# Input projections in steps of 512 moving columns, one tile of tokens to a PSUM bank, the three pairs of tiles one weight step apart

## The chip, the cores and the metric

One Trainium2 chip, one of its cores. The metric is the device time of one execution in microseconds (us). TensorE is PE in the rows, VectorE is DVE, ScalarE is ACT, GpSimd is POOL and SyncE, which issues the loads here, is SP.

## What is computed

Two layers of a hybrid backbone over 512 latent tokens and 256 context tokens of width 1024, all in float32. Each layer normalises and modulates its tokens, projects them with one matrix of 1024 x 4096 into eight parts of 512 columns, runs attention and retention heads on the parts, projects out, and ends in a mixture of experts. The change touches only the input projection and what takes its results out of PSUM:

```python
h = _modulate(x, norm_mix_w, sh_a, sc_a)
hc = _modulate(ctx, norm_mix_w, sh_ac, sc_ac)
qa, ka, va, qb, kb, vb, gfw, gbw = jnp.split(h @ w_in, splits, axis=-1)
na[0] = _rmsnorm(na[0], na_q_norm)     # parts 0 and 1, by heads of 64
na[1] = _rmsnorm(na[1], na_k_norm)
qb, kb = _axial_rope(qb), _axial_rope(kb)   # parts 3 and 4, latents only
# parts 6 and 7 are gates and go through silu; the context goes through the same projection
```

In the second and last layer the context needs only parts 1, 2, 4 and 5.

## The kernel before

**Products.** A float32 product is made of three products of a reduced form (fp32r): the high part of the tokens times the high part of the weights, the low part of the tokens times the high of the weights, and the high times the low. ScalarE writes the high part of each piece of weights (`high_w`, L1283), VectorE the low part (`low_wc`, L1765). The tokens are turned on TensorE eight blocks at a time (`turn_h`, L934), and both parts of them are taken out of PSUM by `evac_h` (ScalarE, L1276) and `low_h` (VectorE, L1759).

**Steps and slots.** The 768 tokens are six tiles of 128, or three pairs. The weights come in 32 steps `w` a layer, four to each of the eight parts. A step is 512 KB: four blocks of 128 rows by 256 columns. `proj_slots` lists the slots: one slot is one step on one pair of tiles, 2 tiles x 4 blocks x 3 products = 24 matmuls of 256 moving columns (L978). A pair's results fill one bank of PSUM, 256 columns for each of its two tiles; a bank is complete after two steps, and six banks are in use (`proj_bank`). Layer 0 has 96 slots, layer 1 has 80, since parts 0, 3, 6 and 7 have only two pairs there. After the first steps all pairs use a step in turn before the next step begins.

**Weights.** There are three buffers of weights. SP loads step w when the last slot of step w-3 is done (`load_w`, L519). The split of step w is queued on ScalarE and VectorE two slots after that one (`split_at`), behind what those engines have in their order until then.

**Results.** Each complete bank is a unit. Parts 0 and 1 (`norm`): ScalarE squares it (L1350), VectorE sums by heads, GpSimd takes the inverse root (L754), and VectorE multiplies twice into a row buffer (`norm_back`, L1825 and L1828). Parts 3 and 4 (`rope`): seven instructions of VectorE (L1843 to L1852). The rows are then turned by four transposes on TensorE (`turn`, L954) through bank 6 and taken out by ScalarE (L1329). Parts 2 and 5 are copied, the gates take a tanh on ScalarE and a multiply on VectorE.

**Beside it.** Between slots TensorE computes the modulation vectors in pieces (`ada_piece`, L914), one every second slot from slot 10 (`PIECES_AT`); their 1 MB each is loaded by SP (L503) into two buffers, and SP's list `todo`, sorted by slot, sets the order of these loads against those of the weights. At the start of a layer the rows of tokens come one tile after another out of a chain of VectorE and GpSimd (L1751, L733), and the first slots are placed between the turns of the tiles.

Of the kernel before, what the change touches and what calls it, by code (L numbers as in the profile page):

```python
# [23 lines left out]
P = 128  # L24
# [27 lines left out]
PIECES_AT = 10  # L52
TURNS_AT = 6
# [25 lines left out]
def build(nc, A):  # L79
    stack = ExitStack()  # L80
    with stack:
# [84 lines left out]
        wc = [area(i * 8 * K, (4, HC)) for i in range(3)]  # L166
        wc_lo = [split(f"wc_lo{i}", arena_at + 4 * i * 8 * K, [4, HC]) for i in range(3)]
        wc_hi = [split(f"wc_hi{i}", arena_at + 4 * (i * 8 + 4) * K, [4, HC]) for i in range(3)]
# [216 lines left out]
        def split_at(l):  # L385

            return {step_end(l, w - 3) + 2: w for w in range(3, N_STEPS)}

        def turns_at(l):

            with_row = [n for n, u in enumerate(proj_units(l)) if needs_row(u)]
            return {max(proj_units(l)[n][3] + 2, TURNS_AT + m): n for m, n in enumerate(with_row)}

        def proj_units(l):

            return [(w // 4, p, w // 2 % 2, s) for s, (w, p) in enumerate(proj_slots(l)) if w % 2]

        def unit_at(l):

            return {u[3]: n for n, u in enumerate(proj_units(l))}  # L400

        def proj_bank(u):

            return PS[3 * u[2] + u[1]]

        def last_in_bank(l, w, p):

            return max([n for n, u in enumerate(proj_units(l)) if u[1] == p and u[2] == w // 2 % 2
                        and 4 * u[0] + 2 * u[2] + 1 < w], default=None)
# [20 lines left out]
        def after_slot(l, s):  # L430

            p = (s - PIECES_AT) // 2 + ada_start(l)
            return p if s >= PIECES_AT and s % 2 == 0 and p < len(ada_pieces(l)) else None

        def piece_slot(l, p):
            return PIECES_AT + 2 * (p - ada_start(l))
# [32 lines left out]
        def latents_done(l, c):  # L469

            return max(s for s, (w, p) in enumerate(proj_slots(l)) if w // 4 == c and p < 2)
# [18 lines left out]
        def _(sp):  # L490
# [69 lines left out]
            for l in range(DEPTH):  # L560
# [19 lines left out]
                todo += [(end[19] + 6, "bias_first", 0)]  # L580
                todo += [(latents_done(l, c) + 2, "rows_out", c) for c in (5, 6)]
                todo += [(latents_done(l, c) + 6, "rows_in", c) for c in (5, 6)]
# [3 lines left out]
                def rows_out(c):  # L586

                    last = max(n for n, u in enumerate(units) if u[0] == c and u[1] < 2)
# [310 lines left out]
        def _(pe):  # L899
            for l in range(DEPTH):  # L900
# [45 lines left out]
                def turn(n):  # L946
# [4 lines left out]
                    for i in range(4):  # L951
                        f, tile = divmod(i, 2)
                        o = tile * HC + f * P
                        mm = pe.transpose(PS[6][:, i * P:(i + 1) * P], rowbuf[m % 2][:, o:o + P], ident[:, :])  # L954
# [4 lines left out]
                for s, (w, p) in enumerate(slots):  # L959
# [12 lines left out]
                    bank = PS[3 * (w // 2 % 2) + p]  # L972
                    for tile in range(2):
                        t = 2 * p + tile
                        for k in range(4):
                            kk = 4 * (w % 2) + k
                            for i, (x, y) in enumerate(((h_hi, wc_hi), (h_lo, wc_hi), (h_hi, wc_lo))):
                                mm = pe.matmul(bank[:, tile * HC:(tile + 1) * HC], x[:, kk, t * P:(t + 1) * P],  # L978
                                               y[w % 3][:, k, :], start=(kk == 0 and i == 0 and tile == 0),
                                               stop=(kk == KD - 1 and i == 2), skip_group_check=True)  # L980
# [7 lines left out]
                    if s in (0, 1, 3, 4):  # L988
                        turn_h({0: 2, 1: 3, 3: 4, 4: 5}[s])
# [277 lines left out]
        def _(act_e):  # L1267
# [40 lines left out]
            for l in range(DEPTH):  # L1308
# [9 lines left out]
                def evac_row(n):  # L1318
                    c, p, half, _ = units[n]
# [3 lines left out]
                    out = dst[:, 2 * half:2 * half + 2, 2 * p * P:(2 * p + 2) * P]  # L1323
                    src = PS[6][:, :].rearrange("p (a b) -> p a b", a=2)
                    if c in (3, 4) and 2 * p < LAT:
                        out = dst[:, 2 * half:2 * half + 2, 0:SEQ]\
                            .rearrange("p a (r c) -> p a c r", r=ROWS)[:, :, 2 * p * QBLK:(2 * p + 2) * QBLK, :]
                        src = PS[6][:, :].rearrange("p (a c r) -> p a c r", a=2, r=ROWS)
# [3 lines left out]
                for s in range(len(slots) + 2):  # L1332
                    if s in at:
                        n = at[s]
                        c, p, half, _ = units[n]
                        kind = KIND[c]
                        bank = proj_bank(units[n])
                        two = bank[:, :].rearrange("p (a b) -> p a b", a=2)
                        cols = slice(half * HC, (half + 1) * HC)
# [11 lines left out]
                        elif kind == "v":  # L1351
                            act_e.activation({2: va, 5: vb}[c][:, 2 * p:2 * p + 2, cols], two, ACT.Copy)\
                                .then_inc(S(l, "act_rel"), 1)
                        elif kind == "gate":
                            act_e.activation({6: gf, 7: gb}[c][:, 2 * p:2 * p + 2, cols], two, ACT.Tanh, scale=0.5)\
# [3 lines left out]
                    if s in (3, 4):  # L1359
                        evac_h(l, s + 1)  # L1360
# [229 lines left out]
        def _(dve):  # L1590
# [200 lines left out]
            for l in range(DEPTH):  # L1791
# [39 lines left out]
                def rope(n):  # L1831
                    _, p, _, slot = units[n]
                    t = 2 * p
# [3 lines left out]
                    if t >= LAT:  # L1837
# [3 lines left out]
                    v = bank[:, :].rearrange("p (t h a b) -> p t h a b", t=2, h=2, a=4)  # L1841
                    q = sqbuf[n % 2].rearrange("p (t h a b) -> p t h a b", t=2, h=2, a=4)
                    link(dve.tensor_tensor(row.rearrange("p (t h d) -> p t h d", t=2, h=2),  # L1843
                                           bank[:, :].rearrange("p (t h d) -> p t h d", t=2, h=2),
                                           cosF[:, t:t + 2, :].unsqueeze(2).broadcast_to([P, 2, 2, RD]), ALU.mult))
                    sn = sinF[:, t:t + 2, :].rearrange("p t (a b) -> p t a b", a=2)
                    for ax in range(2):
                        s2 = sn[:, :, ax:ax + 1, :].broadcast_to([P, 2, 2, 32])
                        link(dve.tensor_tensor(q[:, :, :, 2 * ax, :], v[:, :, :, 2 * ax + 1, :], s2, ALU.mult))
                        link(dve.tensor_tensor(q[:, :, :, 2 * ax + 1, :], v[:, :, :, 2 * ax, :], s2, ALU.mult))  # L1850
# [19 lines left out]
                for s in range(len(slots) + 1):  # L1870
# [13 lines left out]
                    if kind == "gate":  # L1884
                        c, p, half, _ = units[at[s]]
# [338 lines left out]
```

## Time and profile before

| | |
|---|---|
| median of 3 runs | 2461.91 us (2460.16 to 2466.33) |
| profiled execution | 2461.66 us |
| its span, first to last instruction | 2459.8 us |
| mean granted TensorE clock | 0.940 of full speed |
| TensorE busy | 2185.3 us, 89% of the span |
| projections, layer 0 | 55.8 us to 388.4 us of the span |
| projections, layer 1 | 1328.2 us to 1611.0 us |

The profile times every instruction of one execution. Its chain of work that ended last goes back from the last instruction to whatever released each step, and so says which engine sets the time at each place. A matmul's duration in it holds its latency; what a stream of matmuls costs is the distance between their starts. "Granted clock" 1.00 is TensorE at 2.4 GHz, 0.50 is 1.2 GHz.

### The profile page before, as it was taken

Reading aid. Unit: us, or ns where it says so; the run is one execution under the profiler, and the core shown is the slowest. Engines: PE = TensorE matmul, PEld = TensorE weight load, DVE = VectorE, ACT = ScalarE, POOL = GpSimd, SP = SyncE. Lnnn points to the kernel's source line nnn. Section 1 sums busy time; section 2 is a strip of 40 time slices with the busy share of each in tenths; the row PEclk is TensorE's granted clock in tenths of the full one; section 3 lists DMA queues with packets and bytes.
Section 4 is the critical chain, followed back from the end, with each engine's and each line's share of the span. In section 5 each row is a group of like instructions: output and inputs, shape, how many; then the busy total and the mean of one; then the engine's idle time right before and its main releaser. Section 6 shows DMA issues by size and latency. Waiting matters only on the chain.

```text
span 2459.8 us, 37702 instructions
## 1 busy us (share of the span) xinstructions
PE 2185.3 (89%) x12824; PEld 1804.7 (73%) x12824; DVE 1562.8 (64%) x2276; ACT 1350.4 (55%) x1947; POOL 819.3 (33%) x636
## 2 busy tenths in 40 slices
PE   3899998889499999999962999998859999999994
PEld 1888997764378888888852889977448888888883
DVE  2433324543578888888858424255358888888885
ACT  1221224651178888888853222255128888888883
POOL 2210003450044444544525100044114445445451
PEclk6999999999689999999986999999959999999997
DMA  7265343121489999999933452432269999999983
GB/s 292 103 210 193 121 126 99 54 64 40 200 314 369 370 366 359 365 361 371 367 123 142 159 204 93 149 106 74 73 235 341 354 362 362 355 360 357 355 340 126
DMA packets 120522, 579.10 MB, mean 235 GB/s; under 512 B 23664, under 2 KB 25456, under 8 KB 97904
## 3 DMA queue, kind: packets, MB, share of 16 engines
q1 hardware_dynamic: 100848, 556.82, 61.0%
q0 software_dynamic: 19584, 21.03, 2.5%
q8 instruction: 62, 1.02, 0.2%
q14 instruction: 28, 0.23, 0.0%
HBM read 575.67 MB, written 50.86 MB: 255 GB/s over the span
## 4 chain that ended last, share of the span: by engine, by line
PE 81%; DVE 8%; POOL 3%; DMA 2%; ACT 2%; issue 2%; POOLq 1%; SPq 0%; ACTq 0%; DVEq 0%
PE PS L1223 43%; PE PS L978 20%; PE PS L1131 4%; PE PS L1250 2%; PE PS L914 2%; PE PS L1204 1%; PE PS L1007 1%; PE PS L1022 1%; PE PS L1041 1%; DVE arena L2112 1%; DVE arena L1751 1%; PE PS L1157 1%; DMA arena<-in_ada_w 1%; POOLq L358 1%; PE PS L954 1%
## 5 line engine op out<-in xcount | busy, mean ns | idle before, releaser
L1548 ACT ACTIVATE w_hi<-arena 128x1024 fp32r<-128x1024 f32 x768 | 800.5, 1062 | 109.4 <-PE PS L1223 102.6
L2082 DVE TENSOR_TENSOR w_lo<-arena,w_hi 128x1024 fp32r<-128x1024 f32 x640 | 800.2, 1307 | 26.3 <-ACT w_hi L1548 20.5
L978 PE MATMUL PS<-wc_hi,h_hi 128*128 128x256 f32 x1408 | 411.8, 292 | 27.7 <-DVE h_lo L1759 22.6
L978 PE MATMUL PS<-wc_hi,h_lo 128*128 128x256 f32 x1408 | 403.1, 286 | 0.0
L978 PE MATMUL PS<-wc_lo,h_hi 128*128 128x256 f32 x1408 | 403.1, 286 | 0.0
L885 POOL TENSOR_TENSOR w_lo<-arena,w_hi 128x1024 fp32r<-128x1024 f32 x128 | 347.0, 2711 | 116.0 <-ACT w_hi L1548 116.0
L1223 PE MATMUL PS<-w_hi,x_hi 128*128 128x512 f32 x1024 | 318.1, 392 | 4.3 <-ACT w_hi L1548 4.3
L978 PEld LDWEIGHTS PS<-wc_hi,h_hi 128*128 128x128 f32 x1408 | 274.9, 195 | 62.6 <-issue 62.6
L1223 PE MATMUL PS<-w_lo,x_hi 128*128 128x512 f32 x1024 | 317.6, 391 | 0.0
L1223 PE MATMUL PS<-w_hi,x_lo 128*128 128x512 f32 x1024 | 317.0, 391 | 0.0
L978 PEld LDWEIGHTS PS<-wc_hi,h_lo 128*128 128x128 f32 x1408 | 275.5, 196 | 0.0
L978 PEld LDWEIGHTS PS<-wc_lo,h_hi 128*128 128x128 f32 x1408 | 274.9, 195 | 0.0
L1223 PEld LDWEIGHTS PS<-w_hi,x_hi 128*128 128x128 f32 x1024 | 193.6, 189 | 45.3 <-ACT w_hi L1548 5.1
L1223 PEld LDWEIGHTS PS<-w_hi,x_lo 128*128 128x128 f32 x1024 | 193.6, 189 | 40.6
L1223 PEld LDWEIGHTS PS<-w_lo,x_hi 128*128 128x128 f32 x1024 | 193.3, 189 | 40.4
L1765 DVE TENSOR_TENSOR wc_lo<-arena,wc_hi 128x1024 fp32r<-128x1024 f32 x64 | 79.3, 1240 | 219.3 <-ACT wc_hi L1283 219.3
L859 POOL COPY tabs<-tabs 128x1 int32 (+1 forms) x68 | 48.8, 718 | 376.1 <-ACT arena L1533 365.3
L1223 PE MATMUL PS<-w_hi,a_hi 128*128 128x512 f32 x512 | 165.3, 404 | 0.0
L1223 PE MATMUL PS<-w_lo,a_hi 128*128 128x512 f32 x512 | 158.8, 391 | 0.0
L1223 PE MATMUL PS<-w_hi,a_lo 128*128 128x512 f32 x512 | 158.4, 391 | 0.0
L1283 ACT ACTIVATE wc_hi<-arena 128x1024 fp32r<-128x1024 f32 x64 | 67.4, 1055 | 108.8 <-DMA arena<-in_w_in 108.8
L1223 PEld LDWEIGHTS PS<-w_lo,a_hi 128*128 128x128 f32 x512 | 96.0, 188 | 21.3 <-DVE w_lo L2082 0.2
(214 smaller groups left out, 3005.5 us busy)
## 6 DMA issues: line engine op xcount, KB each, us to landing
arena<-in_exp_w_gate SPq DMA_DIRECT2D x64, 2048.0 KB, 10.3
arena<-in_exp_w_up SPq DMA_DIRECT2D x64, 2048.0 KB, 9.9
arena<-in_exp_w_down SPq DMA_DIRECT2D x64, 2048.0 KB, 8.8
arena<-in_w_in SPq DMA_DIRECT2D x64, 512.0 KB, 3.8
arena<-in_ada_w SPq DMA_DIRECT2D x20, 1024.0 KB, 4.9
bc<-in_ada_w SPq DMA_DIRECT2D x20, 1024.0 KB, 4.8
arena<-y_d SPq DMA_DIRECT2D x20, 512.0 KB, 8.8
arena<-in_ada_w SPq DMA_DIRECT2D x4, 2048.0 KB, 14.3
```

Of the source, the lines that this page charges most:

```text
L358: eng.drain().then_inc(met, 1)
L859: pool.tensor_copy(y_idx[s], y_place[:, column]).then_inc(S(l, "y_idx_cp"), 1)
L885: pool.tensor_tensor(w_lo[u % N_W][:, :, :], raw(s, u), w_hi[u % N_W][:, :, :].bitcast(F32), ALU.subtract).then_inc(S(l, "wlo_pool"), 1)
L914: mm = pe.matmul(PS[7][32 * j:32 * j + 32, :], sc32[:, k, :], w[:, j, :], start=(k == 0), stop=(k == KD - 1), skip_group_check=True)
L978: mm = pe.matmul(bank[:, tile * HC:(tile + 1) * HC], x[:, kk, t * P:(t + 1) * P], y[w % 3][:, k, :], start=(kk == 0 and i == 0 and tile == 0),
L1131: mm = pe.matmul(PS[OUT_BANKS[(c * nt + t) % N_OUT]][:, :], (mixT_na, mixT)[k // 4][:, k % 4, t * P:(t + 1) * P], (wo0, wo1)[c][:, k, :], ...
L1223: mm = pe.matmul(banks[k][:, :], x[k], w[u % N_W][:, k, :], start=start and i == 0 and (k == 0 or not one), stop=stop and i == 2 and (k == ...
L1250: mm = pe.transpose(PS[4 + 3 * half][:, f % 2 * P:(f % 2 + 1) * P], act[:, f * P:(f + 1) * P], ident[:, :])
L1283: act_e.activation(wc_hi[w % 3][:, :, :], wc[w % 3], ACT.Copy).then_inc(S(l, "wch_ready"), 1)
L1548: act_e.activation(w_hi[u % N_W][:, :, :], raw(s, u), ACT.Copy).then_inc(S(l, "whi_ready"), 1)
L1765: dve.tensor_tensor(wc_lo[w % 3][:, :, :], wc[w % 3], wc_hi[w % 3][:, :, :].bitcast(F32), ALU.subtract)\
L2082: dve.tensor_tensor(dst, src, hi.bitcast(F32), ALU.subtract).then_inc(S(l, ready), 1)
```

## The change

A weight step becomes two blocks of 128 rows by 512 columns, again 512 KB and again four steps to a part. A slot is one step on one tile: 2 blocks x 3 products = 6 matmuls of 512 moving columns, which read their columns as two runs of 256. There are twice as many slots (192 and 160) of a quarter of the matmuls each. A tile has its own bank for all eight parts, and a unit is complete after four steps; the numbers of units, of their instructions and of turns are as before. The pairs are one step apart: while pair 0 is at step w, pair 1 is at w-1 and pair 2 at w-2, so that a part is complete at different times for different pairs. All slot numbers in the orders of the other engines are about doubled.

The bank of a tile is needed again for its next part five slots after the unit's last slot where a round has three pairs, and three slots after it where it has two. TensorE waits there for the norm's or rope's row as well. A load of weights reads two runs of 2 KB a partition where it read one of 4 KB.

```diff
-PIECES_AT = 10
-TURNS_AT = 6
+PIECES_AT = 20
+TURNS_AT = 13
...
-            return [(w, p) for p in range(proj_pairs(l, 0)) for w in range(3)] \
-                + [(w, p) for w in range(3, N_STEPS) for p in range(proj_pairs(l, w // 4))]
+            steps = [(w, p) for p in range(proj_pairs(l, 0)) for w in range(3 - p)]
+            for phase in range(3, N_STEPS + 2):
+                for p in (2, 1, 0):
+                    w = phase - p
+                    if w < N_STEPS and p < proj_pairs(l, w // 4):
+                        steps.append((w, p))
+            return [(w, 2 * p + tile) for w, p in steps for tile in range(2)]
...
-            return {step_end(l, w - 3) + 2: w for w in range(3, N_STEPS)}
+            return {step_end(l, w - 3) + 4: w for w in range(3, N_STEPS)}
...
+            out = {}
+            for n in with_row:
+                c, _, s = proj_units(l)[n]
+                out[max([s + 2 * proj_pairs(l, c) - 1, TURNS_AT] + [x + 1 for x in out])] = n
+            return out
...
-            return [(w // 4, p, w // 2 % 2, s) for s, (w, p) in enumerate(proj_slots(l)) if w % 2]
+            return [(w // 4, t, s) for s, (w, t) in enumerate(proj_slots(l)) if w % 4 == 3]
...
-            return PS[3 * u[2] + u[1]]
+            return PS[u[1]]
...
-            p = (s - PIECES_AT) // 2 + ada_start(l)
-            return p if s >= PIECES_AT and s % 2 == 0 and p < len(ada_pieces(l)) else None
+            p = (s - PIECES_AT) // 4 + ada_start(l)
+            return p if s >= PIECES_AT and s % 4 == 0 and p < len(ada_pieces(l)) else None
...
-                sp.dma_start(wc[w % 3], A["w_in"][l, w]).then_inc(S(l, f"wc_in{w % 3}"), 16)
+                c, half, k = w // 4, w // 2 % 2, w % 2
+                src = A["w_in"][l, 4 * c:4 * c + 4].rearrange("(h s) p k x -> s p h k x", s=2)[half]
+                sp.dma_start(wc[w % 3].rearrange("p h k x -> p h (k x)"),
+                             src[:, :, 2 * k:2 * k + 2, :].rearrange("p h k x -> p h (k x)"))\
+                    .then_inc(S(l, f"wc_in{w % 3}"), 16)
...
-                        pe.wait_ge(S(l, "hT_ready"), 4 * p + 4)
-                        pe.wait_ge(S(l, "hlo_ready"), 4 * p + 4)
-                    before = last_in_bank(l, w, p) if w % 2 == 0 else None
+                        pe.wait_ge(S(l, "hT_ready"), 2 * t + 2)
+                        pe.wait_ge(S(l, "hlo_ready"), 2 * t + 2)
+                    before = last_in_bank(l, w, t) if w % 4 == 0 else None
...
+                        if needs_row(units[before]):
+                            pe.wait_ge(S(l, "row_ready"), n_row[before])
+                    for k in range(2):
+                        kk = 2 * (w % 4) + k
+                        for i, (x, y) in enumerate(((h_hi, wc_hi), (h_lo, wc_hi), (h_hi, wc_lo))):
+                            mm = pe.matmul(PS[t][:, :], x[:, kk, t * P:(t + 1) * P], y[w % 3][:, :, k, :],
+                                           start=(kk == 0 and i == 0), stop=(kk == KD - 1 and i == 2))
...
-                    if s in (0, 1, 3, 4):
-                        turn_h({0: 2, 1: 3, 3: 4, 4: 5}[s])
+                    if s in (3, 4, 7, 8):
+                        turn_h({3: 2, 4: 3, 7: 4, 8: 5}[s])
...
-                    if s in (1, 3, 4):
-                        low_h(l, {1: 3, 3: 4, 4: 5}[s])
+                    if s in (4, 7, 8):
+                        low_h(l, {4: 3, 7: 4, 8: 5}[s])
```

What is cut out fits the instructions that take the units out of PSUM to one tile of 512 columns instead of two tiles of 256, and doubles the remaining slot numbers.

## Rows read from the trace of the kernel before

**Rows 1.** Page, the chain that ended last: shares by line.

```profile
PE PS L1223 43%; PE PS L978 20%; PE PS L1131 4%; PE PS L1250 2%; PE PS L914 2%; PE PS L1204 1%; PE PS L1007 1%; PE PS L1022 1%; PE PS L1041 1%; DVE arena L2112 1%; DVE arena L1751 1%; PE PS L1157 1%; DMA arena<-in_ada_w 1%; POOLq L358 1%; PE PS L954 1%
```

**Rows 2.** Page, costliest groups: one of the three products of the projections.

```profile
L978 PE MATMUL PS<-wc_hi,h_lo 128*128 128x256 f32 x1408 | 403.1, 286 | 0.0
```

**Rows 3.** Stretches: length, busy time (instructions) by engine, then granted clock.

```profile
290.49:388.41 97.92, 97.91 (x817) 97.70 (x815) 20.33 (x21) 20.66 (x28) 1.85 (x1) 1.00 0.33 100
1536.14:1611.02 74.88, 74.87 (x625) 74.66 (x623) 17.69 (x17) 18.27 (x24) 1.85 (x1) 1.00 0.43 131
```

**Rows 4.** Timeline of PE in the experts: start us, us, instruction; eighteen rows.

```profile
725.62 0.62 PE L1223 MATMUL PS<-w_hi,x_hi 128*128 128x512 f32 x2
...
733.33 0.63 PE L1223 MATMUL PS<-w_lo,x_hi 128*128 128x512 f32 x2
```

**Rows 5.** Page, costliest groups: the two splits of a weight step.

```profile
L1765 DVE TENSOR_TENSOR wc_lo<-arena,wc_hi 128x1024 fp32r<-128x1024 f32 x64 | 79.3, 1240 | 219.3 <-ACT wc_hi L1283 219.3
...
L1283 ACT ACTIVATE wc_hi<-arena 128x1024 fp32r<-128x1024 f32 x64 | 67.4, 1055 | 108.8 <-DMA arena<-in_w_in 108.8
```

**Rows 6.** Timeline at the start of layer 0; in brackets the idle time before.

```profile
65.63 1.22 PE L934 MATMUL PS<-ident,arena 128*128 128x128 f32 x8 [0.48 <-DVE h_lo L1759]
...
69.33 0.69 DVE L1816 TENSOR_REDUCE small<-arena 128x8 f32<-128x512 f32 x1
...
71.45 1.28 DVE L1759 TENSOR_TENSOR h_lo<-PS,h_hi 128x512 fp32r<-128x512 f32 x2
...
72.88 0.55 PE L978 MATMUL PS<-wc_hi,h_hi 128*128 128x256 f32 x1 [3.16 <-DVE h_lo L1759]
```

**Rows 7.** Chain in layer 0's first slots: start us, us, what.

```profile
72.88 5.46 PE PS L978 x24
...
98.22 4.61 PE PS L978 x24
102.83 0.44 PE PS L954 x4
...
106.13 0.99 PE PS L914 x8
```

**Rows 8.** PE's waits, 40 to 400 us: total, times, longest.

```profile
PE PS L978 <- DVE wc_lo L1765: 2.8, 1, 2.8
```

**Rows 9.** Timelines of DVE and PE at the start of layer 1.

```profile
1349.74 0.68 DVE L1816 TENSOR_REDUCE small<-arena 128x8 f32<-128x512 f32 x1
...
1352.18 1.27 DVE L1759 TENSOR_TENSOR h_lo<-PS,h_hi 128x512 fp32r<-128x512 f32 x2
...
1353.61 0.55 PE L978 MATMUL PS<-wc_hi,h_hi 128*128 128x256 f32 x1 [10.45 <-DVE h_lo L1759]
...
1368.63 0.48 PE L978 MATMUL PS<-wc_hi,h_hi 128*128 128x256 f32 x1 [2.28 <-DVE wc_lo L1765]
```

**Rows 10.** Loads: KB each and median us to landing; last the 24 modulation pieces.

```profile
arena<-in_w_in SPq DMA_DIRECT2D x29, 512.0 KB, 3.7
arena<-in_w_out SPq DMA_DIRECT2D x2, 2048.0 KB, 8.8
arena<-in_exp_w_down SPq DMA_DIRECT2D x64, 2048.0 KB, 8.8
DMA to landing us min/median/max: 4.7/4.8/8.9
```

**Rows 11.** Timelines of ACT and DVE: one unit of the norm.

```profile
154.48 0.60 ACT L1350 ACTIVATE arena<-PS 128x512 f32<-128x512 f32 x1 [2.52 <-PE PS L978]
...
158.54 0.69 DVE L1828 TENSOR_TENSOR arena<-arena,nag 128x512 f32<-128x512 f32 x1
```

**Rows 12.** Timeline of DVE: the first instructions of two successive rope units.

```profile
233.51 0.69 DVE L1843 TENSOR_TENSOR arena<-PS,tabs 128x512 f32<-128x512 f32 x1 [4.21 <-PE PS L978]
...
236.39 0.69 DVE L1843 TENSOR_TENSOR arena<-PS,tabs 128x512 f32<-128x512 f32 x1
```

More of the change, by code:

```diff
@@ L164, in build @@
         h_lo = split("h_lo", arena_at + 4 * 24 * K, [KD, TOK])
-        wc = [area(i * 8 * K, (4, HC)) for i in range(3)]
-        wc_lo = [split(f"wc_lo{i}", arena_at + 4 * i * 8 * K, [4, HC]) for i in range(3)]
-        wc_hi = [split(f"wc_hi{i}", arena_at + 4 * (i * 8 + 4) * K, [4, HC]) for i in range(3)]
+        wc = [area(i * 8 * K, (2, 2, HC)) for i in range(3)]
+        wc_lo = [split(f"wc_lo{i}", arena_at + 4 * i * 8 * K, [2, 2, HC]) for i in range(3)]
+        wc_hi = [split(f"wc_hi{i}", arena_at + 4 * (i * 8 + 4) * K, [2, 2, HC]) for i in range(3)]
         ada_w = [area(GF, (4, CH)), bcs[:, 0:2048].rearrange("p (a b) -> p a b", a=4)]
@@ L469, in latents_done @@
         def latents_done(l, c):
-            return max(s for s, (w, p) in enumerate(proj_slots(l)) if w // 4 == c and p < 2)
+            return max(s for s, (w, t) in enumerate(proj_slots(l)) if w // 4 == c and t < LAT)
         def ret_parts(l):
@@ L586, in rows_out @@
                 def rows_out(c):
-                    last = max(n for n, u in enumerate(units) if u[0] == c and u[1] < 2)
+                    last = max(n for n, u in enumerate(units) if u[0] == c and u[1] < LAT)
                     sp.wait_ge(S(l, "act_rel"), n_act[last])
@@ L951, in turn @@
                     for i in range(4):
[L952 to L954 removed]
+                        mm = pe.transpose(PS[6][:, i * P:(i + 1) * P], rowbuf[m % 2][:, i * P:(i + 1) * P],
+                                          ident[:, :])
                     mm.then_inc(S(l, "trow_done"), 1)
@@ L958, in _ @@
                 turn_h(1)
-                for s, (w, p) in enumerate(slots):
+                for s, (w, t) in enumerate(slots):
                     if s == step_start(l, w):
@@ L1318, in evac_row @@
                 def evac_row(n):
-                    c, p, half, _ = units[n]
+                    c, t, _ = units[n]
                     m = n_row[n] - 1
@@ L1322, in evac_row @@
                     act_e.wait_ge(S(l, "trow_done"), m + 1)
[L1323 to L1328, printed above, removed]
+                    out = dst[:, :, t * P:(t + 1) * P]
+                    src = PS[6][:, :].rearrange("p (a b) -> p a b", a=4)
+                    if c in (3, 4) and t < LAT:
+                        out = dst[:, :, 0:SEQ].rearrange("p a (r c) -> p a c r", r=ROWS)[:, :, t * QBLK:(t + 1) * QBLK, :]
+                        src = PS[6][:, :].rearrange("p (a c r) -> p a c r", a=4, r=ROWS)
                     act_e.activation(out, src, ACT.Copy)\
@@ L1334, in _ @@
                         n = at[s]
-                        c, p, half, _ = units[n]
+                        c, t, _ = units[n]
                         kind = KIND[c]
                         bank = proj_bank(units[n])
-                        two = bank[:, :].rearrange("p (a b) -> p a b", a=2)
-                        cols = slice(half * HC, (half + 1) * HC)
                         if kind == "gate" and KIND[units[n - 1][0]] != "gate":
@@ L1831, in rope @@
                 def rope(n):
-                    _, p, _, slot = units[n]
-                    t = 2 * p
+                    _, t, slot = units[n]
                     row = row_free(n)
```

58 lines of the change are left out of this document (23 added, 35 removed).

## The prediction

> **What bounds the kernel now.** I read the chain that ended last first. TensorE holds most of it, and the projections (L978) are a fifth [rows 1]. So a cheaper matmul there counts in full, as long as nothing makes TensorE wait. The stretches come next: late in each layer's projections TensorE runs without a gap at the full clock. 816 matmuls of 256 columns take 97.92 us, 0.1200 us each, and another 624 take 74.88, again 0.1200 [rows 3]. At 2.4 GHz 256 columns are 0.1067 us, so 13.3 ns of each are not columns. The experts' matmuls are of the new size, also in fp32r, with weights of their own for each and groups of six a bank. Their starts lie (733.33 - 725.62) / 34 = 0.2268 us apart, of which 0.2133 are columns: 13.5 ns again [rows 4]. The remainder is paid per matmul, whatever its width.
>
> The starts of the layers differ from that. There TensorE waits for tiles of tokens and for the first split weights, and after each such wait its first matmuls run at the low clock [rows 6 to 9].
>
> **Width.** Three groups of 1408 matmuls [rows 2] become 2112. Each new one saves 2 x 0.1200 - 0.2268 = 0.0132 us, together 28.0 us. Some eight new slots will run at the low clock after waits; I count no saving for their 48, 0.6 us: **-27.4**. Uncertain is the operand: two runs of 256 columns, where the experts' is one run. Nothing in the trace shows such a read. Bounds: 0.2268 as there, or 2 x 0.1200 as if it were two matmuls. I take the first, since each run is as long as an operand that is read at a column a cycle today.
>
> Of such a matmul the row says 13 ns of fixed cost [rows 3, 4]. The Trainium skill (TensorE: Matmul & The Clock Gate, "Back-to-back issue gap") gives only about 2.5 ns for a warm one. By that the width would save 2112 x 2.5 ns = 5.3 us instead of 28.0. The rows measure both widths in this kernel, so the sum goes by them. The same skill (Advanced Engine Details and Errata, "Memory Cachelines") warns that a non-contiguous access pattern slows matmuls significantly; it says so of PSUM, and the new output is one contiguous bank. If it held for the operand read too, it is the no-saving case below; no row here shows it.
>
> **Instructions moved, at no cost.** Units, transposes, evacuations and splits keep their numbers and sizes. ScalarE and VectorE are far from full in the stretches (20 us of 97.92 each) [rows 3]. The loads keep their bytes in shorter runs: w_out with runs of 2 KB and w_down with runs of 4 KB both land in 8.8 us for 2048 KB [rows 10], so I leave 3.7 us for a step. If that cover failed, it would be the late weights below.
>
> **Slack that shrinks.** A new slot is 6 x 0.2268 = 1.36 us. (a) From the release of a weight buffer to the first use of the step that refills it lie eight slots, 10.9 us (six before, 17.3; with two pairs, four, 11.5). The refill needs 3.7 landing + 1.06 + 1.24 split [rows 5, 10] + about 0.3 of hand-over = 6.3. Before, 11.5 gave no wait at all in the last stretch [rows 3]. No cost. (b) A bank is needed again after five slots, 6.8 us; a norm takes 158.54 + 0.69 - 154.48 = 4.75 from the start of its square [rows 11], and a rope 2.88 [rows 12]. No cost while a round has three pairs. (c) Where it has two, in layer 1 at parts 0 and 3, three slots, 4.1 us, are left, and four tiles come in a row. Norm: the first row is ready at 4.8 after its slot. Each further one holds VectorE about 2.2 (three instructions of 0.69 and a short one), and two splits of 1.24 stand between: the fourth is ready at 4.8 + 6.6 + 2.5 = 13.9. TensorE asks for it after six slots and three turns of 0.44 [rows 7], at 9.5. **+4.4**, in four waits of about 1 us. Rope: four times 2.88 is 11.5, asked for at 9.5 plus two modulation pieces of 0.99 [rows 7], so **+0.2**. Behind a waiting TensorE stands nothing but its own slots; ScalarE and VectorE wait for these.
>
> **Start of layer 0.** Before, TensorE waits 3.16 us until 72.88 for the low part of tile 3, which VectorE runs at 71.45 only, since from 69.33 it does the norm of the first unit [rows 6]. The new order has no unit before slot 16, so `low_h(3)` comes 2.1 earlier. At 65.6 both orders wait for the same turn, the new one with one slot more behind it (1.4). Its wait after that is about 1.3; a wait of 0.48 [rows 6] left the clock up, one of 3.16 brought it down and made the slot 5.46 instead of 24 x 0.12 = 2.88 [rows 7]. I take it to stay up: 2.6. Step 3 needs 6.3 and has the four slots from 12 to 15, 5.4: a wait of 0.9 in place of 2.8 [rows 8], 1.9 gained, and its slow slot (4.61 - 2.88 = 1.7) [rows 7]. Together **-9.7**.
>
> Then something new comes late. TensorE wants the first modulation piece (8) after slot 20. SP loads it behind step 5, and that waits for slot 19. Before, the same two loads stood together, but two slots of 2.88 and a wait lay between them and the use. The piece lands in 4.7 to 8.9 us [rows 10]; with 512 KB ahead of it I take 6.1 plus 0.4 of issue, less the 1.4 of slot 20: a wait of 5.1, and 2.6 of low clock after it as at 72.88: **+7.7**. In layer 1 the first piece is behind step 6, which waits for slot 15: covered.
>
> **Start of layer 1.** `low_h(3)` moves from 1352.18 to where the norm began, 1349.74: 2.4 [rows 9]. One more slot is done before that wait (1.4). The turn of tile 4 now falls into the low clock (0.9 lost). Step 3 has four slots and two turns, and its wait of 2.28 at 1368.63 [rows 9] goes with its 1.7 of low clock. 2.4 + 1.4 - 0.9 + 2.3 + 1.7 = **-6.9**.
>
> **Sum.** -27.4 - 9.7 + 7.7 - 6.9 + 4.4 + 0.2 = -31.7 against the profiled execution's 2461.66 (span 2459.8 and 1.9 around it): 2430.0. That execution is 0.25 below the median of the runs, so 2430 stands for the median too. What follows the projections is unchanged and only starts earlier.
>
> **Rivals.**
> 1. *The new waits are covered.* The piece lands in time or step 3 has already held TensorE up, and norms overlap better: 2430 - 7.7 - 4.4 = 2418. For it: the norm rows end early in most of the trace. Against: the loads' order leaves 1.4 us. Chance 0.20.
> 2. *Small waits bring the clock down.* Those of the norm, about 1 us each, lie between 0.48 (stayed up) and 2.28 (fell) [rows 6, 9]. Two falls at 2.6 and two at 1.7 make 8.6, and a piece landing in 8.9 instead of 6.1 adds 2.8: 2441. Chance 0.22.
> 3. *The width saves nothing* (two runs cost two matmuls, or the fixed cost is not per matmul): 2430 + 27.4 = 2457. Against it stand the equal remainders of rows 3 and 4. By the skill's 2.5 ns it would be 2452. Chance 0.08.
> 4. *Slower: weights come late, step after step.* The loads share the queue with 1 MB pieces, ScalarE and VectorE take their splits only behind units, and each step then waits. 56 steps (29 a layer, less the first) have to wait 31.7 / 56 = 0.57 us on average before the gain is gone: a refill of 11.5 instead of 6.3 us. That is a landing of 8.9, the worst seen, at every step. At 1 us each it is 2430 + 56 = 2486, and more if the clock falls. For it: the shorter slack of (a). Against: 11.5 sufficed. Chance 0.08.
>
> **How the numbers follow.** The forecast has 0.42, and cases 1 and 2 are its bounds: 2418 and 2441. The range goes to 2444 at the upper end, for both bounds of the waits with a step or two late as well, and leaves out cases 3 and 4 and a little more, 0.2. A measurement of this kernel tells from no change what is over 0.3%, 7.4 us. The forecast and cases 1 and 2 are faster (0.84); case 3 gives 0.07 within 0.3% and 0.01 faster; case 4 gives 0.08 slower.
>
> **What would show it.** Right: starts of L978 about 0.227 us apart; 2112 of them; projections of layer 0 that end some 17 us earlier (15.1 of width, and the two sums of the start); no wait for L1765 beyond the first steps; a wait of L914 for its load of about 5 us once, in layer 0; waits for DVE L1828 of about 1 us, four times, in layer 1. Wrong: starts 0.24 apart, or waits for L1765 in every step, or a granted clock below 1.00 in the stretches that are without a gap now.

## The result, and the profile after

The changed kernel takes 2432.05 us (2427.23 to 2438.72, 4 runs) against 2461.03 us (2458.06 to 2466.33, 4 runs) for the one before in the same session: a ratio of 0.9882, 95% interval 0.9852 to 0.9911. The forecast was 2430, with 2418 to 2444. The profiled execution took 2431.07, with a span of 2429.3.

The page of the changed kernel, its groups of projections, its chain by line and its loads:

```profile
span 2429.3 us, 33527 instructions
...
PE PS L1232 44%; PE PS L988 19%; PE PS L1140 4%; PE PS L1259 2%; PE PS L926 2%; PE PS L1016 1%; PE PS L1031 1%; PE PS L1213 1%; PE PS L1050 1%; DVE arena L2116 1%; DMA arena<-in_ada_w 1%; DVE arena L1757 1%; POOLq L358 1%; PE PS L1166 1%; PE PS L964 1%
...
L988 PE MATMUL PS<-wc_hi,h_hi 128*128 128x512 f32 x704 | 288.4, 410 | 12.4 <-DVE h_lo L1765 11.2
...
arena<-in_w_in SPq DMA_DIRECT2D x64, 512.0 KB, 3.6
```

Three such groups of 704 are the 2112 matmuls [rows 2]. A load of a step still lands in about 3.6 us, though in runs half as long [rows 10].

The stretches without a gap at the end of each layer's projections, busy time by engine and granted clock as in [rows 3]:

```profile
284.08:372.52 88.44, 88.43 (x390) 72.87 (x389) 19.60 (x21) 20.08 (x27) 2.02 (x1) 1.00 0.37 110
1511.89:1578.57 66.68, 66.67 (x294) 54.86 (x293) 16.86 (x17) 17.70 (x23) 1.95 (x1) 1.00 0.49 146
```

88.44 / 390 = 0.2268 us a matmul, to the fourth digit what the experts' matmuls take [rows 4]. The clock is 1.00. Of the weight loads only 72.87 us are busy, where they filled the stretch before [rows 3].

What TensorE waits for in layer 0 (us in total, times, longest):

```profile
PE PS L926 <- DMA arena<-in_ada_w: 4.8, 1, 4.8
PE PS L946 <- DVE h_lo L1765: 3.1, 1, 3.1
...
PE PS L988 <- DVE wc_lo L1771: 0.7, 1, 0.7
```

And in layer 1:

```profile
PE PS L988 <- DVE h_lo L1765: 11.0, 2, 6.6
...
PE PS L964 <- DVE arena L1834: 1.6, 3, 0.7
```

The new wait for the modulation piece is there, once, in layer 0. Step 3 costs 0.7 in place of 2.8 [rows 8]. In layer 1 the wait for the tokens is 6.6 in place of 10.45, the 2.28 for step 3 is gone [rows 9], and short waits for norm rows are new. The length of the wait for the tokens isn't its price: it also depends on when TensorE arrives.

The chain through the start of layer 0, start and length of each piece:

```profile
64.43 1.94 PE PS L946 x8
66.37 4.82 PE PS L988 x18
...
84.62 5.74 PE PS L988 x24
90.37 0.37 SPq L529
...
90.78 5.62 DMA arena<-in_ada_w
...
96.54 1.94 PE PS L926 x8
98.48 2.86 PE PS L988 x6
101.34 0.61 PE PS L964 x4
```

The piece is issued at 90.78, right behind the load of step 5, and lands at 96.40. Then a piece's eight matmuls take 1.94 in place of 0.99 [rows 7] and a slot 2.86 in place of 6 x 0.2268 = 1.36: the low clock behind the wait. From the first turn to here it takes 36.9 us (64.43 to 101.34), and 37.2 before (65.63 to 102.83) [rows 6, 7], but the new order has the first piece and its wait inside, and 102 matmuls of 512 columns where 192 of 256 were.

**Where the time went.** To keep the layers apart I cut each profiled execution at four marks that every kernel here has: POOL's first row of the norm (42.63 in the changed kernel), the last matmul of layer 0's projections (372.12), VectorE's first instruction of the sum that opens layer 1 (1279.45), and the last matmul of layer 1's projections (1578.17). The lengths between the marks (us, from start to start) for every kernel of the study:

| profiled execution | layer 0 projections | between | layer 1 projections | rest |
|---|---|---|---|---|
| before | 344.24 | 908.16 | 314.45 | 849.07 |
| after | 329.49 | 907.33 | 298.72 | 851.13 |
| e1_two_halves | 341.55 | 908.08 | 309.15 | 851.55 |
| e2_one_run | 329.22 | 907.76 | 300.09 | 852.46 |
| e3_early_piece | 322.39 | 907.43 | 299.28 | 851.74 |
| e4_before_low_first | 338.19 | 907.97 | 313.00 | 850.45 |
| e5_load_2_later | 326.61 | 910.36 | 308.65 | 847.47 |
| e6_load_4_later | 351.41 | 904.48 | 346.95 | 850.26 |
| e7_low_h_early | 331.56 | 904.30 | 295.02 | 851.43 |
| e9_no_skew | 325.78 | 903.66 | 299.60 | 850.17 |
| e8_all | 323.70 | 905.60 | 295.02 | 851.49 |
| e10_all_split5_later | 323.93 | 908.15 | 294.44 | 849.26 |
| e11_no_skew_early | 323.41 | 911.34 | 299.92 | 850.43 |
| e12_all_no_skew | 325.09 | 907.33 | 295.86 | 850.54 |

Layer 0 gives 14.75 us and layer 1 15.73, together 30.5, the whole difference of the spans. The two other columns hold code that no experiment touches, and they move by up to 8 and 5 us from one execution to the next; the head before the first mark, left out here, moves by 2. So edits worth a few us are read from the projection columns. Where those hold the same layer twice they agree to 0.3 (after and e2 in layer 0) and 1.4 (after, e2, e3 in layer 1). Each row is still one execution, and the pair of before and e4 below shows that the clock alone can move one by 1.5.

### The profile page after: what moved, and what is told of

Its sections match the earlier page's. It is cut to its first block, busy times and chain, and to the rows that moved or that the text cites. A ratio compares the mean times of both kernels' runs of the same rounds, so it can differ in the third digit from the quotient of the medians.

```text
span 2429.3 us, 33527 instructions
## 1 busy us (share of the span) xinstructions
PE 2159.4 (89%) x10712; PEld 1681.1 (69%) x10712; DVE 1558.0 (64%) x2276; ACT 1351.8 (56%) x1947; POOL 820.0 (34%) x636
## 4 chain that ended last, share of the span: by engine, by line
PE 81%; DVE 8%; DMA 3%; POOL 2%; ACT 2%; issue 2%; POOLq 1%; SPq 0%; ACTq 0%; DVEq 0%
PE PS L1232 44%; PE PS L988 19%; PE PS L1140 4%; PE PS L1259 2%; PE PS L926 2%; PE PS L1016 1%; PE PS L1031 1%; PE PS L1213 1%; PE PS L1050 1%; DVE arena L2116 1%; DMA arena<-in_ada_w 1%; DVE arena L1757 1%; POOLq L358 1%; PE PS L1166 1%; PE PS L964 1%
## 5 line engine op out<-in xcount | busy, mean ns | idle before, releaser
L988 PE MATMUL PS<-wc_hi,h_hi 128*128 128x512 f32 x704 | 288.4, 410 | 12.4 <-DVE h_lo L1765 11.2
L988 PE MATMUL PS<-wc_lo,h_hi 128*128 128x512 f32 x704 | 278.4, 395 | 0.0
L988 PE MATMUL PS<-wc_hi,h_lo 128*128 128x512 f32 x704 | 278.1, 395 | 0.0
L988 PEld LDWEIGHTS PS<-wc_hi,h_hi 128*128 128x128 f32 x704 | 134.7, 191 | 73.8 <-issue 49.0
L988 PEld LDWEIGHTS PS<-wc_lo,h_hi 128*128 128x128 f32 x704 | 134.3, 191 | 29.6
L988 PEld LDWEIGHTS PS<-wc_hi,h_lo 128*128 128x128 f32 x704 | 134.8, 191 | 25.0
L1527 ACT ACTIVATE x_hi<-PS 128x512 fp32r<-128x512 f32 x132 | 71.8, 600 | 71.2 <-PE PS L1213 71.2
```

Of the source, the lines that this page charges most:

```text
L988: mm = pe.matmul(PS[t][:, :], x[:, kk, t * P:(t + 1) * P], y[w % 3][:, :, k, :], start=(kk == 0 and i == 0), stop=(kk == KD - 1 and i == 2))
L1527: act_e.activation(x_hi[:, 4 * half:4 * half + 4, :], PS[half][:, :].rearrange("p (a b) -> p a b", a=4), ACT.Copy)\
```

## The experiments

All compute the whole result. Each time is the median of its runs, beside the kernel before in the same session.

### What the width is worth: two matmuls in place of one

```diff
-mm = pe.matmul(PS[t][:, :], x[:, kk, t * P:(t + 1) * P], y[w % 3][:, :, k, :],
-               start=(kk == 0 and i == 0), stop=(kk == KD - 1 and i == 2))
+for half in range(2):
+    mm = pe.matmul(PS[t][:, half * HC:(half + 1) * HC], x[:, kk, t * P:(t + 1) * P],
+                   y[w % 3][:, half, k, :], start=(kk == 0 and i == 0 and half == 0), ...)
```

> The changed kernel with its new order, banks and loads kept, but each matmul of 512 moving columns issued as two of 256 into the two halves of the bank. Theory (about 13.3 ns of each matmul are not columns): starts 0.120 us apart, 27.4 us given back, about 2459 us, within 0.3% of the kernel before. Rival (the gain came from the new order and start, the width does nothing): about 2432 us as the changed kernel. By the 2.5 ns that the Trainium skill gives (TensorE: Matmul & The Clock Gate, Back-to-back issue gap) it would be about 2437 us.

2452.71 us (2450.96 to 2458.44, 8 runs) beside 2459.2; ratio 0.9977, interval 0.9966 to 0.9988. The stretches without a gap, as pieces of its chain:

```profile
290.83 93.60 PE PS L989 x780
```

780 halves take 93.60 us where 390 whole ones took 88.44: 5.16 us, or 13.2 ns for each whole one, as forecast. In layer 1 588 of them take 70.57 against 66.68 for 294, again 13.2 ns. But over the whole kernel the projection columns differ by 12.06 + 10.43 = 22.5 us (the medians of this run and the next, in one session, by 20.9), not by 27.4. What is left after 5.16 + 3.89 for the 684 matmuls of the gapless stretches is 13.4 us for the other 1428.

That isn't spread evenly. With the starts of the two traces compared one by one, 1430 matmuls that have no turn or piece shortly before them save 18.7 us, 13.1 ns each, in the gapless stretches and outside. The 454 that stand second to seventh behind a turn or a piece save 3.6 us, 8 ns each, and 89 first ones 0.4 us, 4 ns each. The others wait, run at the low clock or stand just ahead of a turn or piece; they differ by 0.1 us in all. So 3.2 of the 4.9 us missing lie right behind turns and pieces. Most of the rest lies in waits and slow slots, above all in layer 1, where the two executions differ in the clock.

The timeline of the changed kernel shows it where the projections alternate with turns and pieces:

```profile
150.27 0.50 PE L988 MATMUL PS<-wc_hi,h_hi 128*128 128x512 f32 x1
150.60 0.39 PE L988 MATMUL PS<-wc_hi,h_lo 128*128 128x512 f32 x1
...
151.76 0.60 PE L964 MATMUL PS<-ident,arena 128*128 128x128 f32 x4
...
154.26 0.39 PE L988 MATMUL PS<-wc_hi,h_lo 128*128 128x512 f32 x1
...
155.42 0.39 PE L988 MATMUL PS<-wc_hi,h_hi 128*128 128x512 f32 x1
...
155.87 0.39 PE L988 MATMUL PS<-wc_lo,h_hi 128*128 128x512 f32 x1
```

Behind a piece or a turn the second to the seventh matmul are each followed after about 0.232 us (154.26 to 155.42 is five of these spacings) before the spacing settles at 0.227. The kernel before shows nothing like it with 256 columns:

```profile
158.12 1.06 PE L914 MATMUL PS<-bc,sc 128*32 128x512 f32 x8
159.12 0.39 PE L978 MATMUL PS<-wc_hi,h_hi 128*128 128x256 f32 x1
159.34 0.28 PE L978 MATMUL PS<-wc_hi,h_lo 128*128 128x256 f32 x1
...
160.66 0.28 PE L978 MATMUL PS<-wc_hi,h_hi 128*128 128x256 f32 x1
```

Eleven spacings from 159.34 to 160.66 are 0.1200 at once. A matmul at 0.232 saves 8 ns instead of 13. Why the spacing is wider there no run shows. Nor does any run tell whether the 13 ns belong to a matmul or to the load of its weights: both kernels and e1 load weights for every matmul.

### What the two runs of the operand cost

```diff
-wc_lo = [split(f"wc_lo{i}", arena_at + 4 * i * 8 * K, [2, 2, HC]) for i in range(3)]
+wc_lo = [split(f"wc_lo{i}", arena_at + 4 * i * 8 * K, [2, CH]) for i in range(3)]
...
-pe.matmul(..., y[w % 3][:, :, k, :], ...)
+pe.matmul(..., y[w % 3][:, k, :], ...)
```

The weights lie in device memory so that a step is one run of 4 KB a partition, and its buffer holds 512 columns in one run.

> The changed kernel with the weights laid out so that a block's 512 columns are one run in memory, and a step is again loaded as one run of 4 KB a partition. Theory (two runs of 256 columns are read at the full rate, and runs of 2 KB land as fast): starts stay at 0.227 us, landing stays at 3.6 us, about 2432 us. Rival (the split operand costs something per matmul, or the short runs delay the loads): starts under 0.2268, or landing under 3.4 us; each 5 ns a matmul would be 10.6 us.

2431.86 us (4 runs) beside 2459.2; ratio 0.9886, interval 0.987 to 0.9903. The stretch in its chain:

```profile
283.65 88.44 PE PS L984 x390
```

The stretch is the same 88.44 us, and a load lands in 3.5 against 3.6. Two runs cost nothing, in the operand or in the load.

### The modulation piece

```diff
-todo += [(piece_slot(l, max(p - 2, ada_start(l))), "piece", p)
+todo += [(8 if l == 0 and p < ada_start(l) + 2 else piece_slot(l, max(p - 2, ada_start(l))), "piece", p)
```

The first two pieces of layer 0 now stand ahead of the loads of steps 3, 4 and 5 in SP's order. The 8 only sorts the list; SP waits for no slot there.

> The changed kernel with the loads of layer 0's first two modulation pieces ahead of those of step 3 in SP's order, not behind step 5. Theory (TensorE's wait of 4.8 us for the piece, and the low clock behind it, are paid in full): the wait is gone, the piece takes 1.0 us, the slot after it 1.6, and the time falls by about 7.2 us to 2425. Rival (another wait takes its place: the norm's rows of part 0 are late instead, or the two loads delay step 3's): a gain under 3 us, with a wait for L1834's row or for the weights in its place.

2425.34 us (2419.99 to 2426.78, 4 runs) beside 2459.2; ratio 0.9859, interval 0.9841 to 0.9876. The load of the first piece, and the chain at the same place:

```profile
54.76 0.70 SPq L511 DMA_DIRECT2D arena<-in_ada_w  x1
...
85.74 7.09 PE PS L988 x30
92.83 0.99 PE PS L926 x8
```

It is issued at 54.76, not at 90.78, ahead of that of step 3 (79.69). The piece now runs at once, at full clock. Layer 0 is 7.1 us shorter, the wait (4.8) and the slow matmuls behind it; the forecast had put 5.1 and 2.6 there.

### The old order of steps

```diff
-steps = [(w, p) for p in range(proj_pairs(l, 0)) for w in range(3 - p)]
-for phase in range(3, N_STEPS + 2): ...
+steps = [(w, p) for p in range(proj_pairs(l, 0)) for w in range(3)] \
+    + [(w, p) for w in range(3, N_STEPS) for p in range(proj_pairs(l, w // 4))]
```

512 columns, but all pairs take a step in turn, as before the change.

> The changed kernel with the order of the steps before: all pairs use a step in turn, none is a step behind. Six tiles then complete a part in a row. Theory (VectorE needs 2.2 us a norm and 2.9 a rope, and a bank comes back after five slots): in layer 0 too the norms' and ropes' rows come late, 1 to 3 us at each of the parts 0, 1, 3 and 4, against about 2 to 3 us saved where the first modulation piece is no longer asked for right behind its load: 2430 to 2442. Rival (the skew is what lets a tile keep one bank): waits at every part, over 2450.

2427.79 us (2424.9 to 2431.14, 4 runs) beside 2459.87; ratio 0.9873, interval 0.9855 to 0.989. The chain where the piece is:

```profile
89.58 5.84 DMA arena<-in_ada_w
95.55 1.06 PE PS L922 x8
96.61 4.33 PE PS L984 x18
```

TensorE waits 1.5 us for the piece here, not 4.8, and the clock stays up. Layer 0 is 3.7 us shorter than after and layer 1 0.9 longer. The step apart isn't what brings the gain, and nothing in the later parts needs it: the only new waits are two of 0.6 for a rope's row, one in each layer. The theory's 1 to 3 us at each part did not come, and the time is below its 2430.

### The start: low parts ahead of the units, in the kernel before

```diff
+                    if s in (1, 3, 4):
+                        low_h(l, {1: 3, 3: 4, 4: 5}[s])
                     kind = KIND[units[at[s]][0]] if s in at else None
                     if kind == "norm":
                         norm_front(at[s])
...
-                    if s in (1, 3, 4):
-                        low_h(l, {1: 3, 3: 4, 4: 5}[s])
```

> The kernel before, with one change: VectorE writes the low parts of tiles 3, 4 and 5 ahead of the units of the same slot, not behind them. Theory (in the start of a layer TensorE waits for the low part of tile 3, and that is late by the norm's work in front of it): layer 0's wait of 3.16 us becomes about 1.1, and its low clock of 2.6 us may go with it; layer 1's wait of 10.45 becomes about 8.0; 4.5 to 7 us less, 2454 to 2457. Rival (the norm, now later, delays the split of step 3, and the waits of 2.8 and 2.3 us there grow by as much): no gain, 2461.

2455.62 us (2451.53 to 2461.83, 12 runs) beside 2459.2; ratio 0.9988, interval 0.9979 to 0.9998. Its waits in layer 0, then the wait for tile 3 alone and the slot behind it in the chain:

```profile
PE PS L978 <- DVE h_lo L1759: 3.4, 2, 2.3
PE PS L978 <- DVE wc_lo L1765: 2.8, 1, 2.8
```
```profile
69.69 0.36 PE L978 MATMUL PS<-wc_hi,h_hi 128*128 128x256 f32 x1 [1.05 <-DVE h_lo L1759]
...
69.69 3.11 PE PS L978 x24
```

Layer 0 is 6.1 us shorter. The wait of 3.16 [rows 6] is 1.05, as forecast (the one of 2.3 is that of the first slot, as before), and the slot behind it takes 3.11 in place of 5.46 [rows 7]. Another 1.5 comes from the clock behind step 3. The wait there is 2.78 in both kernels, but the slot behind it ran at the full clock here and for the most part at the low one before. Length of the slot, then granted clock, here and before:

```profile
92.56:95.50 2.94, 2.94 (x25) 2.94 (x26) 0.00 (x0) 0.00 (x0) 0.00 (x0) 1.00 1.00 403
98.22:102.67 4.45, 4.45 (x25) 4.45 (x25) 0.00 (x0) 0.00 (x0) 0.00 (x0) 0.62 1.02 416
```

In layer 1 the wait for the tokens falls from 10.45 to 8.0, but that for step 3 grows from 2.28 to 4.0: 1.4 us are left, so the rival holds in this layer. The start is a chain of such waits, and the next one takes part of what the first gives. The medians give the edit 3.6 us (by the interval 0.5 to 5.2), half of the 7.5 that the columns of two executions show; 3.6 is below the 4.5 to 7 forecast.

### The same, in the changed kernel

```diff
+                if l == 0 and t == NT - 1:
+                    low_h(l, 2)
                 if t >= 1:
                     mixer_row(l, t - 1)
...
                     mean_square(l, NT - 1)
-                else:
-                    low_h(l, 2)
+                    low_h(l, 3)
                 mixer_row(l, NT - 1)
```

> The changed kernel with the low part of tile 2 (layer 0) and of tile 3 (layer 1) written by VectorE ahead of the next row of tokens, in time in which it waits for GpSimd. Theory (TensorE's waits of 3.1 and 6.6 us there are for these, with the low clock behind them): layer 0 about 2.5 us less and its low clock of 1.7 as well, layer 1 about 3 to 4 less: 2424 to 2427. Rival (the rows of the next tiles, now later by the low part's 1.3 us, are the next wait): no more than 2 us.

2430.12 us (2428.59 to 2431.09, 4 runs) beside 2459.87; ratio 0.9879, interval 0.9862 to 0.9895. Its waits in layer 0:

```profile
PE PS L926 <- DMA arena<-in_ada_w: 4.8, 1, 4.8
PE PS L988 <- DVE h_lo L1765: 4.4, 2, 3.9
```

Layer 1 is 3.7 us shorter; the wait for tile 3's low part there falls from 6.6 to 4.2. In layer 0 the wait only moves, from the turn (3.1) to the slot behind it (3.9), and the layer is 2.1 longer. So the whole stays within the rival's 2 us. The edit should be made in layer 1 alone; that kernel wasn't run.

### How much slack the weights have

```diff
-todo = [(end[w - 3] + 1, "weights", w) for w in range(3, N_STEPS)]
+todo = [(end[w - 3] + 3, "weights", w) for w in range(3, N_STEPS)]
...
-sp.wait_ge(S(l, "slot_done"), end[n - 3] + 1)
+sp.wait_ge(S(l, "slot_done"), end[n - 3] + 3)
```

Every load of weights two slots (2.7 us) later, in the second kernel four slots (5.4 us; + 5 in both lines).

> The changed kernel with each load of weights issued two slots (2.7 us) later than the buffer is free. Theory (10.9 us lie between the release of a buffer and its next use and a refill needs about 6.3): no wait for the split in the stretches, the start of each layer a little later at step 3 (up to 2.7 us each, and the first piece with it), 2432 to 2440 us. Rival (the shorter slack is already used up by loads behind pieces and splits behind units): waits for the split in many steps, tens of us.

> The changed kernel with each load of weights issued four slots (5.4 us) later. Theory: 10.9 - 5.4 = 5.4 us are left for the 6.3 of a refill, so that nearly every step waits about 1 us or more where no piece or turn stretches the slots: 56 steps, 2480 to 2540 us, and the last stretch of layer 1, without pieces and turns, longest against now. Rival (the refill is hidden far better than its parts add up to): under 2450.

Two slots: 2438.89 us (4 runs) beside 2459.87; ratio 0.9916, interval 0.9899 to 0.9934. Four slots: 2503.37 us (2498.09 to 2506.91, 4 runs); ratio 1.018, interval 1.0162 to 1.0198. Waits of TensorE with two slots, layer 0 and then layer 1:

```profile
PE PS L988 <- DVE wc_lo L1771: 3.3, 1, 3.3
...
PE PS L988 <- DVE wc_lo L1771: 4.0, 2, 3.4
```

With four slots, again layer 0 and layer 1:

```profile
PE PS L988 <- DVE wc_lo L1771: 13.7, 9, 6.1
PE PS L988 <- issue: 5.3, 6, 1.5
...
PE PS L988 <- DVE wc_lo L1771: 18.1, 8, 6.1
```

Two slots later the weights are late in the starts, and once more by 0.6 in the last stretch of layer 1. In layer 0 the wait of 3.3 for step 3 even covers that for the piece, so that layer is 2.9 us shorter. Layer 1 is 9.9 longer: 6.3 in its start, 2.7 at part 3, where three rows of the rope now come 0.6 to 0.8 late, and 0.9 behind it. Four slots later the waits recur through both layers, which are 21.9 and 48.2 us longer than after, and the granted clock from 1340 to 1646 is 0.94 on average (0.98 in the changed kernel from 1320 to 1578). They aren't one in every step, as the theory had it, but 17 for the split and 11 that the profile gives to no engine, up to 6.1 long. So in layer 0 behind its start the slack ends between 2.7 and 5.4 us of delay, in layer 1 a little below 2.7, and beyond it the price is steep.

### Together

The first takes the early piece, the early low parts and the one-run operand; the second the early piece and the early low parts, with the split of step 5 one slot later in layer 1.

```diff
-return {step_end(l, w - 3) + 4: w for w in range(3, N_STEPS)}
+return {step_end(l, w - 3) + 4 + (l == 1 and w == 5): w for w in range(3, N_STEPS)}
```

> The changed kernel with three of these edits together: the first two modulation pieces loaded early, the low parts of tile 2 (layer 0) and 3 (layer 1) ahead of the next row, and the weights in one run. If the waits are independent, 2432 - 7 - 6 = about 2419 us; if a later wait (step 3's split in both layers, the norm's rows in layer 1) takes part of it back, 2422 to 2426.

> As the kernel with the early pieces and the early low parts, weights in two runs, and in layer 1 the split of step 5 queued one slot later, behind the last norm of part 0. Theory (VectorE's own work sets the four norm waits there): the last of them is 1.2 us shorter, 1.2 less than without this edit, too little to be told from the runs but seen in the trace: the last turn of the four about 1.2 us nearer to the first. Rival (GpSimd's inverse root sets it): no change.

2420.34 us (2419.42 to 2425.74, 5 runs) beside 2459.27, ratio 0.9843, interval 0.9822 to 0.9864; and 2422.54 us (5 runs), ratio 0.9848, interval 0.9829 to 0.9868. In layer 0 the column (323.7) is within 0.5 of what the single edits add up to; in layer 1 it is that of the early low parts alone (295.0). The later split gives 0.6 us in layer 1, which the medians can't tell: the last of the four turns comes 0.5 us nearer to the first, not 1.2, and its wait of 0.42 is gone. The first is the fastest kernel of the study, 11.7 us under the changed one in median and 10.8 in span.

The last two put the old order of steps under the early piece (e11), and under the early piece and the early low parts (e12). As in e3, two pieces are issued early, not four as the first text has it.

> The changed kernel with its old order of steps (all tiles of a step, then the next step) and the first four modulation pieces of layer 0 loaded from slot 8 on. If the two edits are independent, the median falls by the 1 to 4 us of the old order, which already shortened the wait for the piece from 4.8 to 1.5, and the early piece can only give back that 1.5 and the low clock behind it: 2424, and the gain of the early piece alone (about 7) does not add. Rival: the old order brings a gain of its own, and both add: 2418 to 2420.

> As the run of all three edits (2420), but with the old order of steps and the two-run operand. By my theory neither the skew nor the form of the operand matters once the piece comes early and the low parts come ahead of the rows: 2418 to 2423. Rival: with the old order the splits of the starts come later against their use, and the waits of layer 1's start grow: 2424 to 2428.

2429.68 us (2427.95 to 2431.68, 4 runs) beside 2460.45, ratio 0.9876, interval 0.9856 to 0.9895; and 2425.89 us (2423.84 to 2426.9, 4 runs), ratio 0.9861, interval 0.9842 to 0.988. The columns say what the medians blur: with the old order layer 0 is 323.41 and 325.09 against 322.39 and 323.70 with the new one, layer 1 299.92 and 295.86 against 299.28 and 295.02. Once the piece comes early, the step apart is nominally worth 1.7 to 2.2 us in the two layers together, hardly more than one layer differs by between executions (1.4). The second lies in its rival's range (2424 to 2428), but not by its mechanism: the wait for tile 3's tokens in layer 1 is 4.2 with either order. The first of the two missed its forecast of 2424 and is nominally slower than the same order without the early piece, though its layer 0 is 2.4 us shorter and layer 1 the same within 0.3; in the profiled executions 7.7 us lie in the part between, which neither edit touches. Some 3.4 of them are the clock: at two places of the output projection (L1136) some four matmuls start 0.85 us apart in e11 and 0.43 in e9, and the granted clock of the 8 us around the first is 0.79 (574 to 582) against 1.00 (576 to 584). What moves the rest I did not find.

## Why the prediction was right, and where it was not

**Width: right in kind, 4.9 us too large.** The term -27.4 measured -22.5 (e1 against after). The price of 13.2 ns holds where the projections run alone. The step that failed is its use for all 2112: right behind a turn or a piece the first matmul of 512 columns saves about 4 ns and the next six 8 ns, which is 3.2 of the 4.9. The experts' rows [rows 4] come from a stretch without other matmuls, so they couldn't show it. The Trainium skill (TensorE: Matmul & The Clock Gate, "Back-to-back issue gap") has N / 2.4 + 2.5 ns as the isolated gap of a warm matmul, by which the width would be worth an estimated 5.3 us; the pair of 93.60 and 88.44 us measures 13.2 here. The Trainium skill's warning (Advanced Engine Details and Errata, "Memory Cachelines") on non-contiguous patterns did not bear on this operand: 88.44 us for 390 with two runs and with one.

**Start of layer 0: the total right, its parts not.** Forecast -9.7. Without the width (before against e1) layer 0 gained 2.7, and the piece took 7.1 of it, so the start gave 9.8. But I had the clock up, with 0.48 at the turn and a wait of 1.3 behind it. The one wait is 3.1, at the turn, and the turn and the slots behind it are slow (1.94 where the next turn takes 0.87; 4.82 for 18 matmuls, 4.08 at 0.2268). The wait behind the turn did not come, and what that saved the low clock took: two misses that cancel. Step 3 was as forecast: 0.7 against 0.9, at full clock.

**The piece: right.** +7.7 forecast, 7.1 measured by taking it away; wait 4.8 against 5.1.

**Layer 1: 3.0 us better than forecast.** Without the width it gained 5.3 where -6.9 + 4.4 + 0.2 = -2.3 stood. The 0.2 was a slip (four times 2.88 against 9.5 + 1.98 is 0.04), and no turn waits for a rope. About half of the 3.0 is the norm term. The chain of the changed kernel at the four turns:

```profile
1345.99 0.61 ACT arena L1356
...
1350.01 0.69 DVE arena L1834
1350.70 1.13 DVE wc_lo L1771
...
1357.86 0.70 DVE arena L1834
1358.61 0.66 PE PS L964 x4
```

The first row is ready 4.7 after its slot, as forecast. The fourth is ready at 12.6, not 13.9, since one split lies between them, not two: +3.1 against +4.4. TensorE's waits for the rows are 0.73, 0.45 and 0.42. The rest is the start. From VectorE's mark to the end of the first 168 matmuls of 256 columns e1 gained 8.3 on the kernel before, without the latter's first turn, where 6.9 stood. Tile 3's low part came 2.4 earlier as forecast (54.9 us behind the mark in after, e1, e2 and e3, though the waits for it are 6.6 or 8.1; 57.3 before). Missed was the clock behind it: the low clock costs 2.0 in e1 and 2.5 before, and 0.9 more than before was forecast.

**Two misses of opposite sign.** The width was 4.9 too large and the two starts 3.7 too small (-8.0 without the width, where -4.3 stood). That is why the sum came out at 31.7 against 30.5; that it is so close is in part luck.

**The rivals.** Covered waits (2418) needed an edit: the piece came late, the fourth row too. *Small waits bring the clock down* (2441) is refuted for these waits: in the changed kernel the matmuls behind 0.4 to 0.73 us ran at full clock. *The width saves nothing* (2457) is refuted by e1. *Weights late in every step* did not occur, but its break-even was put too high: four slots later is a refill of 11.7 us, 0.8 over the slack in each of 56 steps, by that sum 2475, and it measured 2503, 44 us slower than the kernel before. The sum counted an even wait for weights alone. The waits for the split and those without an engine add up to 41.5 us there, and the two layers lose 70; the others are waits for rows and pieces that come with them and the low clock behind the longer ones.

## What to carry to other kernels

A fixed cost per matmul read from a stretch of one kind of matmul holds for such stretches; where kinds alternate, read the spacing there, at both widths. When slots get shorter, look first for loads that stand in the queue behind one that waits for a late slot: one line that put two loads ahead of it gave 7 us, a quarter of what the whole change did. And cut the trace at marks that every kernel shares: it shows in which part an edit of 2 to 4 us acts, which medians of a few runs blur. But it is one execution of each, so take what is near 1.5 us as open, and follow the clock behind each wait.

## What the runs showed of the hardware

- A matmul of 512 columns starts 0.2268 us behind its neighbour in an unbroken run, but about 0.232 for the second to seventh behind a transpose or a piece (93 such places in the changed kernel); with 256 columns it is 0.1200 in both places.
- The length of a wait alone doesn't tell the clock behind it. In e6 waits of 1.46, 2.15, 2.69 and 3.38 us left it up, and in e11 one of 2.60. The same wait of 2.78 for step 3 left it up in e4 and brought it down six matmuls later in the kernel before. Behind 2.28 in the kernel before [rows 9], and 3.1 in the changed one, the matmuls were slow at once, and behind one of 2.45 in e6 after three of them; from 1384.14 on they start 0.43 us apart (e6, timeline of TensorE, with the wait of 3.38 last):

```profile
1383.32 0.47 PE L988 MATMUL PS<-wc_hi,h_hi 128*128 128x512 f32 x1 [2.45 <-issue]
...
1384.14 0.63 PE L988 MATMUL PS<-wc_hi,h_hi 128*128 128x512 f32 x1
1384.56 0.63 PE L988 MATMUL PS<-wc_hi,h_lo 128*128 128x512 f32 x1
...
1610.88 0.47 PE L988 MATMUL PS<-wc_hi,h_hi 128*128 128x512 f32 x1 [3.38 <-DVE wc_lo L1771]
1611.18 0.39 PE L988 MATMUL PS<-wc_hi,h_lo 128*128 128x512 f32 x1
```
